# A hybrid decoder block on 8 cores: mixing in halves, query weights loaded during the mixing, short last batches, a later wait for the first norm's constants

### What is the reference?

```python
h = _layer_norm(h, ln0_g, ln0_b)
# mixer: proj = h @ w_in; a causal multi-scale pooling branch and a gated-DeltaNet branch
merged = jax.nn.sigmoid(gate_pool) * y_a + jax.nn.sigmoid(gate_delta) * y_b   # y_a = pooled @ w_br_pool, y_b = o @ w_br_delta
mix = merged @ w_out
h = _layer_norm(ALPHA * h + mix, ln1_g, ln1_b)
# experts: 8 heads, a query of 2 x 128 each, 128 keys per half, 16 best of the 128 x 128 experts
q = h @ wq;  s1, s2 = scores of the two halves;  idx, gate = top 16 of the sums, softmax
act = gelu(sum_d(u_tab[idx] * h)) * gate
out = sum over the 128 picked experts of act * v_tab[idx]
h = _layer_norm(ALPHA * h + out, ln2_g, ln2_b)
```

### What was edited?

- The first wait of DVE in `embed_norm_phase` (mask, gain, bias) moves to the first use of the bias.
- `mix_phase` works in halves of 512 columns: merging, transposes, copies, the output product and the norm, whose normalise, gain and bias passes become two `scalar_tensor_tensor` per half. Transposes and gating of `o` go chunk by chunk.
- `load_query` loads two blocks (1 MB) at once, and all eight pairs are issued during the mixing: two into tiles of their own, six into row buffers of the ring. SP waits for branch A before pairs 4 and 5, and for branch B before pairs 6 and 7. The gain and bias of ln2 are loaded between them.
- In `experts_phase` the first gather into six of the ring's buffers waits for the queries whose weights lay there. Query 1 and scores 0 and 1 come in a new order.
- A batch is activated right after its dots. Batches are thirty of 4 slots, then 2, 2, 1, 1, 1, 1. PE adds all 128 slots and the residual (a diagonal of ALPHA times h1); DVE adds none.
- The last norm reads the accumulator directly, in halves, and each half is stored when it is done.

The diff, cut to its core:

```diff
+                if n == 0:
+                    dve.wait_ge(consts_in, 48)
...
-            dve.wait_ge(consts_in, 48)
...
-            for n in range(2):
-                load_query(sp, k, io, n)
+            load_query(sp, k, io, 0)
             sp.dma_start(k["keys"][:], io["keys"].rearrange("c (n e) -> c n e", e=N_KEYS)).then_inc(k["keys_in"], 16)
-            for n in range(2, QUERY_BUFS):
-                load_query(sp, k, io, n)
+            for i in range(1, 4):
+                load_query(sp, k, io, i)
+            sp.wait_ge(sig["ya"], 1)
+            for i in range(4, 6):
+                load_query(sp, k, io, i)
+            sp.dma_start(k["gain2"][:], row_bcast(io["ln2_g"])).then_inc(k["norm2_in"], 16)
+            sp.dma_start(k["bias2"][:], row_bcast(io["ln2_b"])).then_inc(k["norm2_in"], 16)
+            sp.wait_ge(sig["yb"], NH)
+            for i in range(6, 8):
+                load_query(sp, k, io, i)
...
+            for i in range(NH):
+                act.wait_ge(sig["mt"], i + 1)
+                nc.scalar.copy(mT[:, 4 * i:4 * i + 4, :], TP[:, i].rearrange("p (b t) -> p b t", t=OWN)).then_inc(sig["mT"], 1)
...
+            def turn(i, src):
+                for b in range(4 * i, 4 * i + 4):
+                    last = nc.tensor.transpose(TP[:, i, (b - 4 * i) * P:(b - 4 * i + 1) * P], src[:, b * P:(b + 1) * P], k["ident"][:])
+                return last
...
+            def out(c, i):
+                for b in range(4 * i, 4 * i + 4):
+                    last = mm(MX[:, c, :], mT[:, b, :], WO[:, b, c * 512:(c + 1) * 512], start=b == 0, stop=b == DB - 1)
+                return last
+
             pe.wait_ge(sig["merged"], 1)
-            for b in range(DB):
-                last = nc.tensor.transpose(TP[:, b // 4, b % 4 * P:(b % 4 + 1) * P], MB[:, b * P:(b + 1) * P], k["ident"][:])
-            last.then_inc(sig["mt"], 1)
+            turn(0, MB).then_inc(sig["mt"], 1)
             pe.wait_ge(sig["mT"], 1)
             pe.wait_ge(wo_in, 16)
-            for c in range(NH):
-                for b in range(DB):
-                    last = mm(MX[:, c, :], mT[:, b, :], WO[:, b, c * 512:(c + 1) * 512], start=b == 0, stop=b == DB - 1)
-            last.then_inc(sig["mix"], 1)
-            pe.wait_ge(sig["h1"], 1)
-            for b in range(DB):
-                last = nc.tensor.transpose(TP[:, b // 4, b % 4 * P:(b % 4 + 1) * P], k["h1"][:, b * P:(b + 1) * P], k["ident"][:])
-            last.then_inc(sig["ht"], 1)
+            out(0, 0)
+            pe.wait_ge(sig["merged"], 2)
+            turn(1, MB).then_inc(sig["mt"], 1)
+            out(1, 0)
+            pe.wait_ge(sig["mT"], 2)
+            out(0, 1).then_inc(sig["mix"], 1)
+            out(1, 1).then_inc(sig["mix"], 1)
+            for i in range(NH):
+                pe.wait_ge(sig["h1"], i + 1)
+                turn(i, k["h1"]).then_inc(sig["ht"], 1)
...
+            for c in range(NH):
+                cols = slice(c * 512, (c + 1) * 512)
+                dve.wait_ge(sig["yb"], c + 1)
+                tt(MB[:, cols], YB[:, c, :], k["merge_gates"][:, D + c * 512:D + (c + 1) * 512], ALU.mult).then_inc(sig["mb"], 1)
+                dve.wait_ge(sig["mb"], c + 1)
+                tt(MB[:, cols], MB[:, cols], MA[:, cols], ALU.add).then_inc(sig["merged"], 1)
+            h = lambda i: k["h1"][:, i * 512:(i + 1) * 512]
+            stt = nc.vector.scalar_tensor_tensor
+            for c in range(NH):
+                dve.wait_ge(sig["mix"], c + 1)
+                ch.step(stt(out=h(c), in0=k["h_own"][:, c * 512:(c + 1) * 512], scalar=ALPHA, in1=MX[:, c, :], op0=ALU.mult, op1=ALU.add))
+                ch.mark(nc.vector.bn_stats(stats[:, c, :], h(c)))
+            ch.wait()
+            ch.step(nc.vector.bn_aggr(mv[:], stats[:]))
+            nc.vector.tensor_scalar(std[:], mv[:, 1:2], LN_EPS, None, ALU.add).then_inc(sig["var"], 1)
             dve.wait_ge(norm_in, 32)
-            layer_norm(nc, dve, ch, k["h1"], (stats, mv, std, gain, bias), sig["var"], sig["std"]).then_inc(sig["h1"], 1)
-            dve.wait_ge(sig["h1"], 1)
-
-
-def layer_norm(nc, dve, ch, h, work, var_ready, std_ready):
-
-    stats, mv, std, gain, bias = work
-    for s in range(NH):
-        ch.mark(nc.vector.bn_stats(stats[:, s, :], h[:, s * 512:(s + 1) * 512]))
-    ch.wait()
-    ch.step(nc.vector.bn_aggr(mv[:], stats[:]))
-    nc.vector.tensor_scalar(std[:], mv[:, 1:2], LN_EPS, None, ALU.add).then_inc(var_ready, 1)
-    dve.wait_ge(std_ready, 1)
-    ch.step(nc.vector.reciprocal(std[:], std[:]))
-    ch.step(nc.vector.tensor_scalar(h[:], h[:], mv[:, 0:1], std[:], ALU.subtract, ALU.mult))
-    ch.step(nc.vector.tensor_tensor(h[:], h[:], gain[:], ALU.mult))
-    return nc.vector.tensor_tensor(h[:], h[:], bias[:], ALU.add)
-
-
-def load_query(sp, k, io, n):
-    u = n % QUERY_BUFS
-    sp.dma_start(k["w_query"][u][:], io["w_query"][n].rearrange("p (b c) -> p b c", c=P)).then_inc(k["w_query_in"][u], 16)
+            ch.step(stt(out=h(0), in0=h(0), scalar=mv[:, 0:1], in1=gain[:, 0:512], op0=ALU.subtract, op1=ALU.mult))
+            dve.wait_ge(sig["std"], 1)
+            ch.step(nc.vector.reciprocal(std[:], std[:]))
+            stt(out=h(0), in0=h(0), scalar=std[:], in1=bias[:, 0:512], op0=ALU.mult, op1=ALU.add).then_inc(sig["h1"], 1)
+            ch.step(stt(out=h(1), in0=h(1), scalar=mv[:, 0:1], in1=gain[:, 512:], op0=ALU.subtract, op1=ALU.mult))
+            stt(out=h(1), in0=h(1), scalar=std[:], in1=bias[:, 512:], op0=ALU.mult, op1=ALU.add).then_inc(sig["h1"], 1)
+            dve.wait_ge(sig["h1"], NH)
...
+def load_query(sp, k, io, i):
+
+    sp.dma_start(k["w_query"][i].rearrange("p (n f) -> p n f", n=2), io["w_query"][2 * i:2 * i + 2].rearrange("n p f -> p n f")).then_inc(k["w_query_in"][i], 16)
...
+    SHORT = (2, 2, 1, 1, 1, 1)
+    SIZES = (4,) * ((SLOTS - sum(SHORT)) // 4) + SHORT
+    batches = [range(sum(SIZES[:b]), sum(SIZES[:b + 1])) for b in range(len(SIZES))]
+    end_of = {b.stop - 1: n for n, b in enumerate(batches)}
...
+        shared = [(k["rows"][r], 0 if i < 2 else 2 * (i - 2) + 6) for i, r in enumerate((6, 7, 2, 3, 0, 1, 4, 5))]
+        ROWS = [r for r, _ in own_rows + shared]
+        after_query = [q for _, q in own_rows + shared]
+        RING = len(ROWS)
...
-            for n in range(WBUF, NQ):
-                sp.wait_ge(sig["q_raw"], n - WBUF + 1)
-                load_query(sp, k, io, n)
-            sp.dma_start(gain[:], row_bcast(io["ln2_g"])).then_inc(norm_in, 16)
-            sp.dma_start(bias[:], row_bcast(io["ln2_b"])).then_inc(norm_in, 16)
-            sp.wait_ge(sig["out"], 1)
-            sp.dma_start(io["out"], OUT[:]).then_inc(out_stored, 16)
-            sp.wait_ge(out_stored, 16)
+            for i in range(NH):
+                sp.wait_ge(sig["out"], i + 1)
+                sp.dma_start(half(io["out"], i), half(OUT, i)).then_inc(out_stored, 16)
+            sp.wait_ge(out_stored, 16 * NH)
...
+                elif after_query[s]:
+                    pool.wait_ge(sig["q_raw"], after_query[s])
...
+            query(0)
+            query(1)
+            scores(0)
+            scores(1)
+            query(2)
+            for n in range(3, NQ):
+                query(n)
+                scores(n - 1)
             scores(NQ - 1)
-            for n, s in enumerate(on_tensor):
-                pe.wait_ge(sig["diag"], n + 1)
+            pe.wait_ge(sig["alpha"], 1)
+            for c in range(NH):
+                nc.tensor.matmul(ACC[:, c, :], ALPHAS[:], half(k["h1"], c), start=True, stop=False)
+            for s in range(SLOTS):
+                pe.wait_ge(sig["diag"], s + 1)
                 pe.wait_ge(rows_in[s % RING], 16 * (s // RING + 1))
                 for c in range(NH):
-                    last = nc.tensor.matmul(ACC[:, c, :], DIAG[n % DIAGS][:], ROWS[s % RING][:, D + c * 512:D + (c + 1) * 512], start=n == 0, stop=n == len(on_tensor) - 1)
+                    last = nc.tensor.matmul(ACC[:, c, :], DIAG[s % DIAGS][:], ROWS[s % RING][:, D + c * 512:D + (c + 1) * 512], start=False, stop=s == SLOTS - 1)
...
+            for s in range(SLOTS):
+                dot(s)
+                if s in end_of:
+                    activate(end_of[s])
+                if s % K == HALF_SLOT and s // K + 2 < HEADS:
+                    best(s // K + 2)
...
+            for i in range(NH):
+                ch.mark(nc.vector.bn_stats(stats[:, i, :], ACC[:, i, :]))
             ch.wait()
-            dve.wait_ge(sig["v_used"], len(on_tensor))
-            halves = lambda t: t[:].rearrange("p (a b) -> p a b", a=NH)
-            ch.step(tt(halves(OUT), halves(OUT), ACC[:], ALU.add))
-            dve.wait_ge(norm_in, 32)
-            layer_norm(nc, dve, ch, OUT, (stats, mv, std, gain, bias), sig["var"], sig["std"]).then_inc(sig["out"], 1)
+            ch.step(nc.vector.bn_aggr(mv[:], stats[:]))
+            ts(std[:], mv[:, 1:2], LN_EPS, None, ALU.add).then_inc(sig["var"], 1)
```

(9 more changed lines are left out.)

128 lines of the change are left out of this document (56 added, 72 removed).

### Where does the old version spend its time?

How to read it: one execution, slowest core, us unless ns; L and a number is a source line. 1 busy time by engine, 2 the same in 40 slices (tenths; PEclk the granted TensorE clock), 3 DMA queues, 4 the chain that set the end, 5 groups by cost and what they waited for, 6 DMA issues and landing times. The chain is left out here.

```text
span 1083.3 us, 14215 instructions; the slowest of 8 cores (1067.0 to 1083.3 us)
## 1 busy us (share of the span) xinstructions
PE 807.5 (75%) x5576; PEld 594.8 (55%) x5576; DVE 560.3 (52%) x1162; ACT 231.7 (21%) x499; POOL 310.5 (29%) x292
## 2 busy tenths in 40 slices
PE   1599999997774594899988685576667766666764
PEld 0489999996674584888863385332223322222222
DVE  5835455455474162666652263637465655644444
ACT  2532222222210031233330011312121212121111
POOL 3700000003120004788940031133333333333220
PEclk9999999999896696999999887788888888889897
DMA  6111111114844361111168069999999999999990
GB/s 179 59 42 40 41 57 40 46 53 100 186 138 147 93 208 43 36 39 38 36 242 291 0 224 334 322 300 332 339 338 345 331 341 336 341 339 339 340 332 20
DMA packets 58040, 200.68 MB, mean 185 GB/s; under 512 B 22502, under 2 KB 31334, under 8 KB 40054
## 3 DMA queue, kind: packets, MB, share of 16 engines
q0 software_dynamic: 18432, 134.23, 36.5%
q1 hardware_dynamic: 39542, 65.55, 20.4%
HBM read 194.21 MB, written 5.55 MB: 184 GB/s over the span
## 5 line engine op out<-in xcount | busy, mean ns | idle before, releaser
L1476 PE MATMUL peer_acc<-kT,peer_diag 128*128 128x512 f32 x176 | 94.9, 701 | 47.0 <-ACT peer_diag L1509 47.0
L1476 PE MATMUL peer_acc<-vT,peer_diag 128*128 128x512 f32 x168 | 89.8, 695 | 39.1 <-ACT peer_diag L1509 39.1
L1476 PE MATMUL peer_acc<-peer_rows,peer_diag 128*128 128x512 f32 x160 | 83.9, 685 | 36.5 <-ACT peer_diag L1509 36.5
L1509 ACT ACTIVATE peer_diag<-const_ident,peer_act 128x128 f32<-128x128 f32 x126 | 40.6, 390 | 318.3 <-DVE peer_act L1571 311.6
L1476 PEld LDWEIGHTS peer_acc<-kT,peer_diag 128*128 128x128 f32 x176 | 38.9, 227 | 102.5 <-ACT peer_diag L1509 55.6
L1562 DVE SCALAR_TENSOR_TENSOR vT<-vT,h_own 128x1024 f32<-128x1024 f32 x44 | 53.4, 1224 | 73.2 <-DMA vT<-in_peer_uv,peer_idx 73.1
L1476 PEld LDWEIGHTS peer_acc<-vT,peer_diag 128*128 128x128 f32 x168 | 36.6, 224 | 92.1 <-ACT peer_diag L1509 47.4
L1449 POOL DMA_INDIRECT kT<-in_peer_uv,peer_idx x44 | 46.6, 1060 | 129.2 <-PE peer_acc L1476 112.0
L1562 DVE SCALAR_TENSOR_TENSOR kT<-kT,h_own 128x1024 f32<-128x1024 f32 x44 | 53.3, 1224 | 57.3 <-DMA kT<-in_peer_uv,peer_idx 57.2
L1476 PEld LDWEIGHTS peer_acc<-peer_rows,peer_diag 128*128 128x128 f32 x160 | 34.5, 222 | 85.7 <-ACT peer_diag L1509 44.0
L436 PE MATMUL kv_m<-hT_hi,kv_wl 128*128 128x260 f32 x480 | 77.4, 284 | 0.0
(11 more groups left out here) (322 smaller groups left out, 1465.2 us busy)
## 6 DMA issues: line engine op xcount, KB each, us to landing
w_kv<-in_w_kv SPq DMA_DIRECT2D x16, 512.0 KB, 3.9
own_wg<-in_w_gates SPq DMA_DIRECT2D x8, 1024.0 KB, 5.5
w_query<-in_w_query SPq DMA_DIRECT2D x16, 512.0 KB, 7.6
w_own<-in_w_own SPq DMA_DIRECT2D x10, 512.0 KB, 6.7
own_w<-in_w_own SPq DMA_DIRECT2D x10, 512.0 KB, 6.7
ln_x<-in_x SPq DMA_DIRECT2D x8, 512.0 KB, 4.3
vT<-in_w_branches SPq DMA_DIRECT2D x1, 4096.0 KB, 20.4
mix_w_out<-in_w_out SPq DMA_DIRECT2D x1, 4096.0 KB, 14.1
```

The lines of the kernel that those rows point to most:

```text
L1476: last = nc.tensor.matmul(ACC[:, c, :], DIAG[n % DIAGS][:], ROWS[s % RING][:, D + c * 512:D + (c + 1) * 512], start=n == 0, stop=n == len( ...
L1509: nc.scalar.activation(DIAG[n % DIAGS][:], k["ident"][:], ACT.Copy, scale=ACTV[:, s:s + 1]).then_inc(sig["diag"], 1)
```

### What were the times without the change?

| | us |
|---|---|
| time, median of 3 runs | 1090.44 |
| the runs | 1084.73 to 1093.0 |
| the profiled execution's own time | 1084.99 |
| its span on the slowest core, core 5 | 1083.3 |
| spans of cores 0 to 7 | 1070.8, 1078.4, 1067.0, 1073.0, 1081.4, 1083.3, 1074.1, 1080.3 |
| busy on core 5 (part 1 of the page) | PE 807.5 (75%), DVE 560.3 (52%), POOL 310.5 (29%), ACT 231.7 (21%) |

### What was predicted before the run?

DMA engines bound the expert stage's last 440 us, chained PE, ACT and DVE the rest. Core 5: 1083.3 less 3.0, 9.1, 0.3, 16.8, 12.6 gives 1041.5; slowest core 1045.4, plus half of 5.4: 1048 us, range 1037 to 1060.

### Did it help?

Run time went down by 3.7%.

| | before | after |
|---|---|---|
| median time, us | 1087.59 (4 runs) | 1049.21 (4 runs) |
| the runs | 1084.36 to 1093.0 | 1043.48 to 1064.39 |
| the profiled execution | 1084.99 | 1049.25 |
| span of its slowest core | 1083.3 (core 5) | 1047.6 (core 0) |

The ratio is 0.9625, 95% interval 0.9556 to 0.9694: 3.8% faster. 1048 was predicted, in 1037 to 1060. The highest run, 1064.39, in which two cores of one die took 1057.5 and 1062.7 us at a mean clock of 0.85, was a disturbed one and isn't in the ratio.

A forecast was written before the change was run, and what follows sets the result against it.

The forecast's parts named there:

- First norm: Start of the kernel, DVE's wait moved: 3.0 us saved, within bounds of 1 and 3.7.
- Mixing: Mixing stage before the first query, done in halves: 9.1 us saved, low bound 6.8.
- low clock in the short stages: Rival: low clock costs 2.3 us in the mixing and 1.7 in the tail, total time 1052 us; chance 0.13.
- Score order: Start of the expert stage: scores 1 ahead of query 2 give best(0) its second input 0.3 us sooner.
- Head: Expert stage, gathers without weight loads among them: last row lands at 1040.7 instead of 1057.4 us, 16.8 us saved.
- Cover of slot 12: Expert stage: slot 12, which needs slot 0 used by PE, has 14 us to spare before rows run out.
- starved head: Rival: ACT's 11.41 us stall recurs, delaying slot 12: 3 to 8 us given back, 1052 to 1056; chance 0.12.
- Tail: Last dot to the end, with one slot left and halved norm and store: 13.3 us for 25.9, 12.6 saved.
- The slowest core: Whole kernel: core 1 could be slowest, at 1043.7 us, or 1045.4 with 1.7 around it.
- Weights not the cause: Rival: HBM sharing slows the first slots, 7 to 12 of the 16.8 us stay, 1055 to 1060; chance 0.05.
- Faster gathers: Rival: expert stage gathers at 345 GB/s take 389 us, total time 1040 us; chance 0.04.
- PE as the bound: Rival: at the low clock PE takes 3.4 us a slot, above DMA's 3.1, total 1088 us; chance 0.02.

The follow-up runs named there:

- run 5: Kernel before with only the expert stage's order changed (activation right after dots, short last batches, residual on PE, last norm in halves, score order): ratio 0.9867.
- run 4: Kernel before with only the mixing in halves: ratio 0.9887.
- run 2: Changed kernel with 6.3 MB of query weights loaded a second time, unread, while gathers run: ratio 0.9732, first gather to last dot 413.5 us.
- run 1: Changed kernel with only the early weight loading undone: ratio 0.9789, first gather to last dot 416.6 us.
- run 7: Changed kernel with unneeded PE passes between last query and residual: 24 passes, ratio 0.9656; 60 passes, ratio 0.9829.

### Why was the prediction right, and where it was wrong?

The sum for core 5 was 1041.5 and its span was 1039.1; for the slowest core 1045.4 with what lies around it, and the profiled execution took 1049.25. Several terms missed, with both signs, and the closeness of 1048 owes something to that. Of the 44.2 us by which core 5 is shorter, 3.1 lie between the first norm and branch A, where nothing was changed.

- **First norm, wrong.** The step "tiles 1 and 2 land only by about 11 to 12: DVE soon waits for tile 1 instead" had the mechanism, but the sum still took 3.0 us, "near the upper end, as the removed stall and the earlier tile add up". They don't: before, DVE came to tile 1 just as it landed (six cores went on to it without a wait, two waited 0.3 us), so it moved by 0.2 us. Only the stall counts, 1.4 us, 1.5 at the phase's end. Once the text names the next wait, its landing time is the term, and 2.3 us for tile 0's own work had no right in it.
- **Mixing, right in mechanism and size, with one thing missed.** 9.1 was said; 9.3 came with the halves alone and 9.6 on core 5, and six cores took 47.9 us. On cores 0 and 1 a granted clock of 0.81 left only 0.9 and 3.3 of it. The rival "low clock in the short stages" had priced a slow start, 2.3 us; what came was an evenly reduced speed over the mixing and the queries, 6.8 us, and it set the slowest core.
- **Score order, as said, but not told apart.** 0.3 said, 0.4 measured, 0.3 with the expert stage alone (run 5). But the halved mixing alone, in the old order, moved the same stretch by 0.3 as well (16.2 in run 4).
- **Head, right.** 400.5 us from first gather to last dot was said for core 5, and 401.4 came; the mean was 400.3. Bytes explain it (run 2), and pulling the weights out again restores it (run 1). The gain is 15.9 on core 5 and 13.5 on average, as the other cores had wasted less. The nearly empty DMA window after 597 us was free room in the kernel before, as assumed.
- **Cover of slot 12, right only where no rival came.** "Cover 14 us" went by 2.0 us a query and no stall. Cores 2 and 3 had just that, 14.1 and 13.6 by the same count. On the other six 4.5 to 8.5 were left: ACT's stall took its part on cores 4 to 7, and the clock of 0.81, at 2.4 us a query, on cores 0 and 1 and at the end of core 5. The count is also too long by 1 to 4 us, as run 7 shows; a part of that is the time from the issue of a row to its first bytes. It changed no time here, since the cover held, but the rival "starved head" stood closer than the text had it.
- **Starved head, its cause came and its effect didn't.** ACT stood again on cores 4 to 7, for 5.9 to 9.1 us, as the timeline of core 5 shows, and POOL for 1.8 to 2.8 (above, at 638.08). The rival's working had 11.4 us and slot 12 at 37.5 us; 8.8 came and 35.8:

```profile
637.64 0.27 ACT L1523 COPY peer_q<-peer_qp 128x128 f32<-128x128 f32 x1 [8.76 <-remote]
```

  The stream of these four cores was 400.25, as on the other four. The Trainium skill (Runtime: NRT & Kernel Launch, Instruction fetch mechanics) calls such refills mostly hidden. Here the time was hidden, but by the ring's twelve slots and with at most 4.5 us to spare on core 5, not by the engine, which stood. That the stall is a refill isn't shown: the view of the DMA queues of core 5 for 629 to 637.6 us, while ACT stood, lists packets of the gathers alone.
- **Tail, right, 1.3 us too dear.** 13.3 was said and 12.0 came: PE at the high clock for the last four passes, where the sum had left the low clock open.
- **The slowest core, wrong.** Core 1 at 1043.7 was expected and it took 1043.4, but core 0, which began branch A at 563.3 and had the low clock, took 1047.6. The half of 5.4 us that was added for the median was not seen in the six later runs: their median was 1044.91, half a microsecond from the 1045.4 of the sum, where the kernel before had its median at 1084.99, the very time that the sum was made against.
- **The rivals.** Low clock: came, in another form and on two cores. Weights not the cause: refuted by run 2. Faster gathers: refuted, the steady pace is 338 GB/s; the Trainium skill (DMA: Bandwidth & Descriptors, Specifications) puts a core's share at about 358 GB/s, and no long stretch here reached it (354 was seen over 14 us of plain loads). PE as the bound: refuted; on core 4 the granted clock was 0.82 in 740 to 1000 us, and its stream took 399.8.

Open stays what gives a pair of cores the clock of 0.81. In the output product it was on cores 0 and 1 in the changed kernel and on none in its repetition; on 6 and 7 without the early weights; on 4 and 5 with 24 extra passes, on 4 to 7 with 60; on 4 to 7 with the weights alone. So neither the early loads nor the halved mixing is needed for it. It isn't bound to the mixing either. In the changed kernel cores 4 and 5 had it from 645 us on, with the mixing alone cores 6 and 7 in 100 to 280 us (above) and cores 0 to 3 in 622 to 640, and with the experts alone cores 4 and 5 in the queries. Core 4 of that run in 628 to 645 us, and core 6, columns as in the earlier trace rows:

```profile
628.00:645.00 17.00, 15.82 (x117) 15.39 (x115) 13.84 (x61) 3.71 (x14) 9.89 (x10) 0.81 0.84 297
```

```profile
628.00:645.00 17.00, 15.82 (x142) 15.62 (x140) 15.73 (x75) 3.96 (x17) 7.49 (x8) 1.00 0.84 295
```

The one profile of the kernel before has none, but its other runs show the same pattern in span and mean clock: in one of 1094.94 us cores 6 and 7 took 1093.2 and 1086.0 at 0.863 and 0.873, the others at most 1079.4 at 0.884 to 0.900. That speaks against the change as its cause. It came in pairs of neighbouring cores, and where it lay on the whole mixing it cost each some 6.5 us there.
